# A hybrid decoder layer on eight cores: output weights loaded during attention, two seams reordered, every second tile of x transposed by DMA

## The chip, the cores and the metric

The kernel runs on the 8 cores of one Trainium2 chip. Each core takes 2048 of the 16384 rows of x (a batch element is split over two cores), with its own copy of all weights, and no core talks to another. The metric is the device time in microseconds of the slowest core. A core has five engines that run their own instruction lists and wait for each other on semaphores: PE (matrix products and transposes), ACT, DVE and POOL (element-wise work), and SP, which here only issues DMAs. PE's records also carry its weight loads (PEld). Sixteen DMA engines move data for two queues of this kernel: SP's (called q1, hardware_dynamic, in the profile) and POOL's (q0, software_dynamic), whose loads also cast f32 to bf16.

## The reference, cut to what matters

```python
h = rmsnorm(x, norm_pre)                              # (B, S, 2048)
proj = h @ w_in                                       # 7168 columns: xa ga u v gb q gc
k_m, v_m = split(rmsnorm(mem, mem_norm) @ w_kv)
ya = pool_mixer(xa, pool_w, pool_scale) * silu(ga)    # causal means over 2, 4, 8, 16 rows
yb = spatial_gating(u, layernorm(v), sgu_w, sgu_b) * silu(gb)   # 128 x 128 mixing in chunks
yc = cross_attention(q, k_m, v_m) * silu(gc)          # 4 heads, 256 memory rows
y = concat(rmsnorm(ya), rmsnorm(yb), rmsnorm(yc))     # 3072 columns
x = x + rmsnorm(y @ w_out, norm_post)
```

## The kernel before, in words

The program is one straight line of code. A recording layer (`Prog`) appends every operation to the list of its engine in the order in which the code is written, and derives the waits from the buffers that an operation reads and writes. So the order of the code is the order on each engine, and each engine works its list strictly from the front: an instruction that waits holds up all behind it on that engine, DMA issues on SP and POOL included.

SBUF is cut into 25 pages of 8 KB per partition. A page holds a weight block (1 MB in bf16), a row tile of x in f32, or intermediate values. `pump` loads the next weight blocks of the list `stream` through POOL's queue as far as free pages (`free`) and a cap on blocks in flight allow; `drop` and `wdone` give pages back.

The stages follow each other:

- **V stage.** The 16 row tiles of x (128 rows each) are loaded by SP (`x_load`), normalised (`x_a`: a square with a running sum and a square root on ACT, a reciprocal and a scaling, L394, on DVE), transposed on PE against an identity (`x_pe`: 2 x 8 transposes, L281, and copies out of PSUM on ACT, L408, and DVE, L411), and multiplied with the four blocks of v (`v_mm`: 8 products of 128x512 per call, 32 per tile). `v_ln` then takes the layer norm of v out of PSUM on ACT (L507, L509) and DVE. Products of four tiles fit in PSUM's 8 banks. The first four tiles are interleaved by hand, since the weights are still arriving; tiles 4 to 15 run in a loop in which tile tt's products, tile tt+1's transposes and tile tt+2's `x_a` stand beside each other. `x_dma` transposes through a DMA (`dma_start_transpose`, L417); before, only the 16 halo rows and the memory tokens use it.
- **B stage**, 32 blocks (8 heads x 4 blocks of 512 rows), and **A stage**, 16 blocks (4 groups x 4), in which the keys and values of the memory are computed too. Every finished piece of y goes to DRAM (`y_scr`), and its squares are summed on POOL (L666); `ss_group` turns the last sum of a branch into a row sum by four tiny products on PE (L675). It is put off until `proj` has been called twice more.
- **Attention (C stage)**, 16 blocks n = (head, row block). `c_1a` computes q (32 products), `c_1a_copy` takes it to SBUF, `c_1b` computes scores and the softmax and sends the probabilities through a DMA transpose on SP (L992), `c_2` computes the gate gc (32 products), `c_3` multiplies the transposed probabilities with the values (4 products). In the loop a block runs `c_2(n)`, `c_1a(n+2)`, `c_3(n)`, `c_1b(n+2)`; blocks 14 and 15 have no successor to prepare.
- **Output stage.** For each of 16 row tiles and 4 column strips (`wo_unit`) 24 products, three branches of 8, against the strips of w_out (`wo_load(db)`: three 1 MB blocks by POOL) and against y, which is read back from DRAM (`y_load(tb)`: three 1 MB pages by SP). The first unit stands inside the last attention block, ahead of `c_3(15)`. `gp` is the broadcast row norm_post. Every tile is stored by SP, and `P.barrier()` at the end makes every engine wait for every semaphore.

In the attention loop before the change, `wo_load(0)` comes after block 11, `y_load(0)` and `wo_load(1)` after block 13, `wo_load(2)` after block 14, and norm_post in block 15.

Of the kernel before, what the change touches and what calls it, by code (L numbers as in the profile page):

```python
# [130 lines left out]
NTT = TC // 128  # L131
# [22 lines left out]
def build_program():  # L154
    nc = bass.Bass("TRN2", target_bir_lowering=False)
    P = Prog()
# [290 lines left out]
    for i in range(1, 4):  # L447
        nt_load(i, xrows(i))
    pump(4, waits=[xt_b[2].wtok])
    dma_sp(small[:], small_d, writes=[small_b], sem="d_c0")  # L450
# [82 lines left out]
    x_pe(2)  # L533
    v_mm(2, 0, 0, 0)
    x_pe(3)
    v_mm(3, 0, 0, 0)
    for tt in range(4):
        v_mm(tt, 0, 0, 1)
    x_a(4)
# [5 lines left out]
    vn_b += [nbuf("vn%d" % tt, VN[tt // 4]) for tt in range(NTT)]  # L545
    for kh, part in ((0, 0), (0, 1), (1, 0), (1, 1)):
        for tt in range(3):
            v_mm(tt, 1, kh, part)
            if (kh, part) == (1, 1):
                v_ln(tt)  # L550
    x_pe(4, (7, 7))
    x_a(5)
    v_mm(3, 1, 0)
    v_mm(3, 1, 1)
# [31 lines left out]
    for tt in range(4, NTT):  # L586
        v_mm(tt, 0, 0)
        v_mm(tt, 0, 1)
        if tt + 1 < NTT:
            x_pe(tt + 1)  # L590
        if tt + 2 <= NTT:
            x_a(tt + 2)
        if tt + 2 == NTT:
            x_dma(NTT)
        v_mm(tt, 1, 0)
        v_mm(tt, 1, 1)
        v_ln(tt)
        if tt + 4 <= NTT:
            x_load(tt + 4)
        if tt + 4 > NTT:  # L600
            drop(xt_p[tt % NX])
            if tt == NTT - 1:
                drop(xt_p[0])
            pump(1, cap=8)
        if tt == 5:
            sgu_load()
        if tt == 7:
            sgu_mask()
            pump(2)
        if tt in (8, 9):  # L610
            sgu_bias(tt - 8, v_bank(tt + 3, 1))
# [32 lines left out]
    def finish_y(br, ch, tb, pre_fn, pre_reads):  # L644
# [26 lines left out]
        def ss_group():  # L671
# [7 lines left out]
            P.group("pe", fns, reads=[accl_b], writes=[ssb])  # L679
        pend.append((ss_group, rr["pj"] + 2))  # L680

# [205 lines left out]
    for g in range(4):  # L887
        for tb in range(NTB):
            a_block(g, tb)
            if (g, tb) >= (1, 0) and kvn < 8 and (g < 3 or kvn < 8):  # L890
                if (g * 4 + tb) % 3 != 2 or g == 3:
                    kv_block(kvn)
                    kvn += 1
                    if kvn == 8:
                        drop(memn_p)
            if tb == 3:
                wdone(("xa", g), ("ga", g))
            pump(keep=0, cap=6)
    assert kvn == 8
# [124 lines left out]
    c_setup()  # L1024
    c_1a_copy(0)
    c_1b(0)
    c_1a(1)
    c_1a_copy(1)
    c_1b(1)
    pump(keep=0, cap=6)  # L1030

# [51 lines left out]
    def wo_final(tt, last=False):  # L1083
# [20 lines left out]
        xres.pop(tt)  # L1104

    for n in range(len(blocks)):
        hh, tb = blocks[n]
        c_2(n)
        if n + 1 == len(blocks):
            gp["p"] = dyn()  # L1110
            gp["b"] = nbuf("gpost", gp["p"])
            dma_sp(page_f(gp["p"]), norm_post_d.partition_broadcast(128), writes=[gp["b"]], sem="d_g")
            flush_ss()
            take_orow(0)
            wo_unit(0, 0)
# [8 lines left out]
        if tb == 3:  # L1124
            wdone(("gc", hh))
        if hh < 3:
            pump(keep=0, cap=6)
        if n == 11:
            for db in range(1):
                wo_load(db)  # L1130
        if hh == 3:
            drop(*HT[tb])
            if tb == 1:
                branch_rstd(0)
                y_load(0)
                wo_load(1)
            if tb == 2:
                wo_load(2)
    drop(kv_p, ring_p, acc_p, A0, A0 + 1, PS0, PS1)
# [22 lines left out]
    for tt in range(4, NTT):  # L1162
# [8 lines left out]
        if tt % 4 == 3:  # L1171
            for br in range(3):
                drop(ypage.pop((tt // 4, br))[0])
    P.barrier()

# [83 lines left out]
```

How the kernel before makes its waits and increments, by code:

```python
            def body(eng, lst=lst, own=own, e=e):  # L112
                seen = {}
                for fn, waits, tok in lst:
                    for s, v in waits:
                        if s == own and e == "pe":
                            continue
                        if seen.get(s, 0) >= v:
                            continue
                        eng.wait_ge(sems[s], v)
                        seen[s] = v
                    if fn is None:
                        continue
                    ins = fn(eng)
                    if tok is not None:
                        ins.then_inc(sems[tok[0]], 16 if tok[0] in self.is_dma_sem else 1)
```

## Time and profile before

| what | value |
|---|---|
| median of three runs | 1317.22 us (1316.9 to 1321.84) |
| the profiled execution: its own time | 1316.7 us |
| its span, slowest core (core 6) | 1315.2 us |
| spans of the other cores | 1305.9 to 1314.9 us |
| PE busy on core 6 | 1226.3 us, 93% |
| ACT, DVE, POOL busy | 36%, 37%, 16% |
| mean granted clock of PE on core 6 | 0.973 of 2.4 GHz |
| matrix products in the chain that ended last | 86% of the span |

The span runs from the first to the last instruction of a core; the profiled execution's own time is 1.5 us longer than the span of its slowest core. PE is the busiest engine by far, so a stretch in which it stands still, or works at the lower of its two clocks, is a stretch that the time can lose. All rows below are of core 6 and in microseconds from the start of its span.

### The profile page before, as it was taken

The numbers are of one execution on the slowest core, as the hardware profiler recorded it, in microseconds if no ns is written. First come the engines' busy times: TensorE is split into PE (matmuls) and PEld (weight loads), VectorE is DVE, ScalarE is ACT, GpSimd is POOL, SyncE is SP. The second block draws the span as 40 slices with busy tenths as digits, with TensorE's granted clock in tenths as the row PEclk, the third lists the DMA queues.
The fourth block names the chain that finished last, engine by engine and source line by source line (L and its number), as shares of the span: only waits on it lengthen the run. The fifth ranks groups of instructions, "written<-read, shape, count | busy, mean of one in ns | idle before, by whom it ended". The sixth has DMA issues, their size and how long they took to land.

```text
span 1315.2 us, 17992 instructions; the slowest of 8 cores (1305.9 to 1315.2 us)
## 1 busy us (share of the span) xinstructions
PE 1226.3 (93%) x6208; PEld 583.2 (44%) x6208; DVE 486.6 (37%) x776; ACT 474.0 (36%) x876; POOL 215.3 (16%) x205
## 2 busy tenths in 40 slices
PE   5799999999999999999979999999269999999995
PEld 2345444444444455454534444444124444444442
DVE  4257633332322333444422333333012454443433
ACT  4367633422222222221234555555222222222221
POOL 1000001211211112120110011112122222222221
PEclk9999999999999999998989999999679999999998
DMA  8945323651414243535431331117987291432311
GB/s 189 244 150 162 70 77 72 118 102 38 84 33 77 52 77 74 103 67 104 81 80 33 64 66 38 35 33 131 166 246 186 84 330 67 187 126 103 127 67 65
DMA packets 53052, 138.37 MB, mean 105 GB/s; under 512 B 24897, under 2 KB 37313, under 8 KB 39249
## 3 DMA queue, kind: packets, MB, share of 16 engines
q0 software_dynamic: 7632, 50.86, 22.7%
q1 hardware_dynamic: 45330, 86.36, 20.4%
q8 instruction: 51, 0.84, 0.3%
q14 instruction: 39, 0.32, 0.1%
HBM read 153.39 MB, written 29.36 MB: 139 GB/s over the span
## 4 chain that ended last, share of the span: by engine, by line
PE 87%; DMA 4%; SPq 2%; DVE 2%; ACT 2%; issue 1%; POOL 1%; DVEq 0%; ACTq 0%; POOLq 0%
PE ps L278 86%; SPq L290 2%; DMA mem_pages<-norm_post 2%; DMA mem_pages<-w_pages 1%; DMA mem_pages<-x 1%; PE ps L281 1%; DVE mem_pages L856 1%; ACT mem_pages L983 0%; POOL mem_pages L666 0%; DVE mem_pages L824 0%; ACT mem_pages L509 0%; ACT mem_pages L507 0%; ACT mem_pages L408 0%; ACT L983 0%; POOL accl L666 0%
## 5 line engine op out<-in xcount | busy, mean ns | idle before, releaser
L278 PE MATMUL ps<-mem_pages 128*128 128x512 bf16 (+2 forms) x5760 | 1201.0, 371 | 51.8 <-DMA mem_pages<-y_scr 34.8
L278 PEld LDWEIGHTS ps<-mem_pages 128*128 128x128 bf16 x5760 | 557.3, 98 | 681.6 <-issue 75.2
L666 POOL TENSOR_TENSOR mem_pages<-mem_pages 128x512 f32<-128x512 f32 x72 | 91.1, 1266 | 634.7 <-ACT mem_pages L659 632.4
L653 ACT ACTIVATE mem_pages<-mem_pages,small_c 128x512 bf16<-128x512 f32 x96 | 68.8, 716 | 284.3 <-DVE mem_pages L725 148.6
L1070 DVE SCALAR_TENSOR_TENSOR mem_pages<-ps,stat,mem_pages 128x512 f32<-128x512 f32 x128 | 96.1, 751 | 203.1 <-PE ps L278 182.4
L1078 POOL TENSOR_TENSOR mem_pages<-mem_pages 128x512 f32<-128x512 f32 x64 | 80.9, 1265 | 286.7 <-ACT jk L1075 243.5
L1075 ACT ACTIVATE jk<-mem_pages 128x512 bf16<-128x512 f32 x64 | 40.3, 629 | 219.6 <-DVE mem_pages L1070 219.6
L856 DVE TENSOR_TENSOR mem_pages<-mem_pages 128x526 f32<-128x526 f32 (+3 forms) x80 | 56.0, 700 | 101.5 <-ACT mem_pages L850 96.5
L715 DVE TENSOR_TENSOR mem_pages<-ps,mem_pages 128x512 f32<-128x512 f32 x32 | 22.1, 691 | 141.4 <-PE ps L278 141.4
L701 DVE CAST mem_pages<-ps 128x512 bf16<-128x512 f32 (+1 forms) x24 | 14.4, 602 | 137.7 <-PE ps L278 129.7
L685 ACT ACTIVATE mem_pages<-ps 128x512 f32<-128x512 f32 x96 | 54.6, 591 | 26.4 <-PE ps L278 24.4
L1067 ACT ACTIVATE mem_pages<-ps,stat 128x512 f32<-128x512 f32 x64 | 43.3, 677 | 51.1 <-PE ps L278 38.6
L850 ACT COPY mem_pages<-ps 128x512 f32<-128x512 f32 x32 | 18.7, 586 | 114.6 <-PE ps L278 79.1
L659 ACT ACTIVATE mem_pages<-mem_pages 128x512 f32<-128x512 f32 x96 | 58.8, 613 | 0.0
L293 POOL DMA_DIRECT2D mem_pages<-w_pages x52 | 28.6, 559 | 141.0 <-DVE mem_pages L571 88.0
L394 DVE SCALAR_TENSOR_TENSOR mem_pages<-mem_pages,stat 128x2048 bf16<-128x2048 f32 (+1 forms) x19 | 44.6, 2350 | 2.4 <-DVE stat L257 0.5
L390 ACT ACTIVATE mem_pages<-mem_pages 128x2048 bf16<-128x2048 f32 (+1 forms) x19 | 36.3, 1909 | 20.5 <-DMA mem_pages<-x 20.5
L1098 DVE SCALAR_TENSOR_TENSOR mem_pages<-mem_pages,stat 128x2048 f32<-128x2048 f32 (+1 forms) x19 | 38.2, 2022 | 11.4 <-POOL mem_pages L1078 9.2
L983 ACT ACTIVATE mem_pages<-ps,stat 128x256 f32<-128x256 f32 x64 | 30.3, 473 | 10.2 <-DVE stat L980 4.7
L281 PE MATMUL ps<-ident,mem_pages 128*128 128x128 bf16 x256 | 19.4, 235 | 13.0 <-ACT mem_pages L408 8.4
L257 DVE RECIPROCAL stat<-stat 128x1 f32<-128x1 f32 (+2 forms) x55 | 9.1, 168 | 60.0 <-ACT stat L255 60.0
L824 DVE SCALAR_TENSOR_TENSOR mem_pages<-ps,small_c,mem_pages 128x512 f32<-128x512 f32 x32 | 22.5, 745 | 14.4 <-PE ps L278 14.4
(57 smaller groups left out, 413.0 us busy)
## 6 DMA issues: line engine op xcount, KB each, us to landing
mem_pages<-w_pages POOLq DMA_DIRECT2D x44, 1024.0 KB, 11.2
mem_pages<-x SPq DMA_DIRECT2D x32, 1024.0 KB, 7.4
out<-mem_pages SPq DMA_DIRECT2D x15, 1024.0 KB, 4.8
y_scr<-mem_pages SPq DMA_DIRECT2D x96, 128.0 KB, 2.3
mem_pages<-y_scr SPq DMA_DIRECT2D x12, 1024.0 KB, 19.0
mem_pages<-w_pages POOLq DMA_DIRECT2D x8, 512.0 KB, 17.8
mem_pages<-mem SPq DMA_DIRECT2D x2, 1024.0 KB, 5.4
mem_pages<-mem_norm SPq DMA_DIRECT2D x1, 1024.0 KB
```

The lines of the kernel that those rows point to most:

```text
L278: return lambda e: e.matmul(out, lhsT=lhsT, rhs=rhs, start=start, stop=stop)
L394: P.op("dve", lambda e: e.scalar_tensor_tensor(out=xs, in0=xt, scalar=c, in1=gv, op0=ALU.mult, op1=ALU.mult), reads=[xb, gain["b"], stb], ...
L653: P.op("act", lambda e: e.activation(out=yv, in_=tmp, func=AF.Copy, scale=gbr[:, c:c + 1]), reads=[tmp_b[i], gbr_b], writes=[ring_b[r]])
L659: P.op("act", lambda e: e.activation(out=dst, in_=tmp, func=AF.Square), reads=[tmp_b[i]], writes=[dst_b])
L666: P.op("pool", lambda e: e.tensor_tensor(out=accl_v if last else acc, in0=acc, in1=dst, op=ALU.add), reads=[dst_b, acc_b[tb]], writes=[acc ...
L685: P.op("act", lambda e: e.activation(out=sil_v[i], in_=psb(b), func=AF.Silu), reads=[bank[b]], writes=[sil_b[i]])
L856: P.op("dve", lambda e, o=o, cur=cur, lo=lo, step=step: e.tensor_tensor(out=o[:, lo:528], in0=cur[:, lo:528], in1=cur[:, lo - step:528 - s ...
L1067: P.op("act", lambda e: e.activation(out=ov, in_=psb(bks[0]), func=AF.Identity, scale=sc(rc)), reads=[bank[bks[0]], rbr_b[tb]], writes=[ob ...
L1070: P.op("dve", lambda e, br=br: e.scalar_tensor_tensor(out=ov, in0=psb(bks[br]), scalar=sc(rc + br * 16), in1=ov, op0=ALU.mult, op1=ALU.add ...
L1075: P.op("act", lambda e: e.activation(out=jk_v, in_=ov, func=AF.Square, scale=D ** -0.5, accum_out=sc(so)), reads=[obs[db]], writes=[jk_b, ...
L1078: P.op("pool", lambda e: e.tensor_tensor(out=ov, in0=ov, in1=gv, op=ALU.mult), reads=[obs[db], gp["b"]], writes=[obs[db]])
L1098: P.op("dve", lambda e, o=o, xv=xv: e.scalar_tensor_tensor(out=o, in0=o, scalar=sc(ST_FR + tt), in1=xv, op0=ALU.mult, op1=ALU.add), reads= ...
```

## The change

Six edits, in the order of the program:

1. The first weight blocks are released by the arrival of x tile 1 instead of tile 2; the hand-written order of the first tiles changes (tile 3's transposes one step later, tile 4's transposes ahead of the last quarter of the second half of v instead of behind it, and so ahead of three `v_ln`).
2. Tiles 5, 7, 9, 11, 13 and 15 of x are transposed by DMA (`x_dma`) instead of on PE; x loads are issued two tiles earlier (`x_load(tt + 6)` in tile tt, ahead of that tile's `x_dma`).
3. `ss_group` is put off by three calls of `proj` instead of two.
4. The cap of `pump` is 8 instead of 6 in stages A and C.
5. Between A and C, `c_1a(1)` stands before `c_1b(0)`, and `c_1b(1)` after `c_2(0)`.
6. The loads for the output stage form a queue (`out_q`) that is served after each attention block as soon as the stream of other weights is done and pages are free; and the end waits only on SP, and only for the output stores.

```diff
-    pump(4, waits=[xt_b[2].wtok])
+    pump(4, waits=[xt_b[1].wtok])
...
+    for tt in range(3):
+        v_mm(tt, 0, 0, 1)
     x_pe(3)
-    v_mm(3, 0, 0, 0)
-    for tt in range(4):
-        v_mm(tt, 0, 0, 1)
+    v_mm(3, 0, 0)
     x_a(4)
...
-    for kh, part in ((0, 0), (0, 1), (1, 0), (1, 1)):
+    for kh, part in ((0, 0), (0, 1), (1, 0)):
         for tt in range(3):
             v_mm(tt, 1, kh, part)
-            if (kh, part) == (1, 1):
-                v_ln(tt)
     x_pe(4, (7, 7))
+    for tt in range(3):
+        v_mm(tt, 1, 1, 1)
+        v_ln(tt)
     x_a(5)
+    x_dma(5)
+    x_load(8)
+    x_load(9)
...
-        if tt + 1 < NTT:
+        if tt + 1 < NTT and tt % 2 == 1:
             x_pe(tt + 1)
         if tt + 2 <= NTT:
             x_a(tt + 2)
-        if tt + 2 == NTT:
-            x_dma(NTT)
+            x_load(tt + 6)
+        if tt + 2 <= NTT and (tt % 2 == 1 or tt + 2 == NTT):
+            x_dma(tt + 2)
         v_mm(tt, 1, 0)
         v_mm(tt, 1, 1)
         v_ln(tt)
-        if tt + 4 <= NTT:
-            x_load(tt + 4)
...
-        pend.append((ss_group, rr["pj"] + 2))
+        pend.append((ss_group, rr["pj"] + 3))
...
-            pump(keep=0, cap=6)
+            pump(keep=0, cap=8)
...
     c_1a_copy(0)
+    c_1a(1)
     c_1b(0)
-    c_1a(1)
     c_1a_copy(1)
-    c_1b(1)
-    pump(keep=0, cap=6)
+    pump(keep=0, cap=8)
...
+    out_q = [(3, 0, lambda: wo_load(0)), (3, 0, lambda: wo_load(1)), (3, 0, lambda: wo_load(2)),
+             (3, 13, lambda: y_load(0)), (2, 0, gp_load)]
...
         c_2(n)
+        if n == 0:
+            c_1b(1)
...
-        if hh < 3:
-            pump(keep=0, cap=6)
-        if n == 11:
-            for db in range(1):
-                wo_load(db)
         if hh == 3:
             drop(*HT[tb])
             if tb == 1:
                 branch_rstd(0)
-                y_load(0)
-                wo_load(1)
-            if tb == 2:
-                wo_load(2)
+        pump(keep=0, cap=8)
+        while out_q and snext["i"] == len(stream) and len(free) >= out_q[0][0] and n >= out_q[0][1]:
+            out_q.pop(0)[2]()
...
-    P.barrier()
+    P.lists["sp"].append((None, sorted((s, v) for s, v in P.count.items() if s.startswith("d_o")), None))
```

The lists of three engines show what this moves. On SP, in the V stage, after the loads of the first four tiles (names are those of the tensors: x is the input, w_pages the weight blocks):

```order
-L290 DMA mem_pages<-x 128x2048 x6
+L290 DMA mem_pages<-x 128x2048 x4
+L417 DMA_TRANSPOSE mem_pages<-mem_pages 128x16x128
+L290 DMA mem_pages<-x 128x2048 x4
+L417 DMA_TRANSPOSE mem_pages<-mem_pages 128x16x128
 L290 DMA mem_pages<-sgu_wt 128x1024
 L290 DMA mem_pages<-c_triu 128x128
 L290 DMA mem_pages<-sgu_b 128x1024
-L290 DMA mem_pages<-x 128x2048 x6
+L290 DMA mem_pages<-x 128x2048 x2
+L417 DMA_TRANSPOSE mem_pages<-mem_pages 128x16x128
+L290 DMA mem_pages<-x 128x2048 x2
```

The first transpose is tile 5's; tile 7's stands directly behind the load of tile 11, tile 9's behind that of tile 13 and tile 11's behind that of tile 15. Tiles 13 and 15 have no load of x directly before them.

On PE, from the last block of the A stage to the first attention block, before (L675 is the row sum of a branch, x36 is `c_1a(0)` with four products of the A stage, the rows of x8 are `c_1b(0)` and `c_1b(1)`):

```order
L675 MATMUL ps<-oss,accl 128x1 x4
L278 MATMUL ps<-mem_pages 128x512 x36
L278 MATMUL ps<-mem_pages 128x256 x8
L278 MATMUL ps<-mem_pages 128x512 x32
L278 MATMUL ps<-mem_pages 128x256 x8
L675 MATMUL ps<-oss,accl 128x1 x4
L278 MATMUL ps<-mem_pages 128x512 x68
```

and of the changed kernel, from the same row sum on:

```order
L678 MATMUL ps<-oss,accl 128x1 x4
L278 MATMUL ps<-mem_pages 128x512 x52
L278 MATMUL ps<-mem_pages 128x256 x8
L278 MATMUL ps<-mem_pages 128x512 x16
L678 MATMUL ps<-oss,accl 128x1 x4
L278 MATMUL ps<-mem_pages 128x512 x16
L278 MATMUL ps<-mem_pages 128x256 x8
```

The row sum now comes after the first 16 products of `c_1a(0)`, all of `c_1a(1)` stands ahead of `c_1b(0)`, and the gate's 32 products stand between `c_1b(0)` and `c_1b(1)`.

On POOL, in the attention stage, before (L666 adds a piece's squares, one or two per block; L1078 belongs to the first output unit; each x3 of w_pages is one `wo_load`):

```order
L666 TENSOR_TENSOR mem_pages<-mem_pages 128x512 x16
L293 DMA mem_pages<-w_pages 128x4096 x3
L666 TENSOR_TENSOR mem_pages<-mem_pages 128x512
L666 TENSOR_TENSOR accl<-mem_pages 128x512
L666 TENSOR_TENSOR mem_pages<-mem_pages 128x512
L666 TENSOR_TENSOR accl<-mem_pages 128x512
L293 DMA mem_pages<-w_pages 128x4096 x3
```

and of the changed kernel:

```order
L669 TENSOR_TENSOR mem_pages<-mem_pages 128x512 x2
L293 DMA mem_pages<-w_pages 128x4096 x3
L669 TENSOR_TENSOR mem_pages<-mem_pages 128x512 x10
L293 DMA mem_pages<-w_pages 128x4096 x3
L669 TENSOR_TENSOR mem_pages<-mem_pages 128x512 x9
L669 TENSOR_TENSOR accl<-mem_pages 128x512
L293 DMA mem_pages<-w_pages 128x4096 x3
```

Counted in pieces of y, the three strips are now issued after blocks 1, 7 and 12 instead of after 11, 13 and 14. `y_load(0)` stays after block 13 on SP, and norm_post comes after block 14.

## Rows read from the trace of the kernel before

**Rows 1.** The timeline around the end of attention: start, duration, engine, line, operation.

```profile
905.31 16.81 PE L278 MATMUL ps<-mem_pages 128*128 128x512 bf16 x80
906.39 1.31 SPq L992 DMA_TRANSPOSE mem_pages<-mem_pages  x1
...
922.31 1.76 SPq L992 DMA_TRANSPOSE mem_pages<-mem_pages  x1
...
924.43 12.68 SPq L290 DMA_DIRECT2D mem_pages<-y_scr  x3
...
964.47 13.10 PE L278 MATMUL ps<-mem_pages 128*128 128x512 bf16 x52 [34.79 <-DMA mem_pages<-y_scr]
```

**Rows 2.** Busy time by stretch; the last three columns: granted clock, DMA share, GB/s.

```profile
928.00:930.00 2.00, 1.68 (x12) 0.76 (x10) 0.00 (x0) 0.30 (x1) 2.00 (x3) 1.00 1.04 156
962.00:964.00 2.00, 0.00 (x0) 0.00 (x0) 0.00 (x0) 0.00 (x0) 0.00 (x0) 0.50 1.01 356
```

**Rows 3.** Attention's transposes by line: all 16; block 13's; POOL's issue before it.

```profile
DMA to landing us min/median/max: 3.0/3.1/39.6
...
L992 SPq DMA_TRANSPOSE mem_pages<-mem_pages x1: 1743/1743/1743, 890.6 to 890.6; - x1
DMA to landing us min/median/max: 18.0/18.0/18.0
...
886.19 1.63 POOL L293 DMA_DIRECT2D mem_pages<-w_pages  x3
```

**Rows 4.** V stage: timeline of one tile's transposes and scaling; the chain's pieces.

```profile
90.37 1.06 PE L281 MATMUL ps<-ident,mem_pages 128*128 128x128 bf16 x16
...
94.74 2.35 DVE L394 SCALAR_TENSOR_TENSOR mem_pages<-mem_pages,stat 128x2048 bf16<-128x2048 f32 x1
...
82.73 0.89 PE ps L281 x16
83.63 6.91 PE ps L278 x32
```

**Rows 5.** Line L417; a window of loads alone; POOL's block load; its queue.

```profile
DMA to landing us min/median/max: 2.4/4.2/5.3
...
167.00:168.00 1.00, 1.00 (x7) 0.47 (x5) 0.32 (x2) 0.34 (x2) 0.00 (x0) 1.00 1.01 418
...
137.08 0.53 POOL L293 DMA_DIRECT2D mem_pages<-w_pages  x1 [27.07 <-DVE stat L511]
...
q0 software_dynamic: 7632, 50.86, 22.7%
```

**Rows 6.** The timeline from the first four tiles to tile 6's transposes.

```profile
63.86 1.01 PE L281 MATMUL ps<-ident,mem_pages 128*128 128x128 bf16 x8 [8.45 <-ACT mem_pages L408]
...
65.82 9.11 PE L278 MATMUL ps<-mem_pages 128*128 128x512 bf16 x32 [0.94 <-DVE mem_pages L411]
...
66.38 2.35 DVE L394 SCALAR_TENSOR_TENSOR mem_pages<-mem_pages,stat 128x2048 bf16<-128x2048 f32 x1
...
82.57 1.06 PE L281 MATMUL ps<-ident,mem_pages 128*128 128x128 bf16 x16
```

**Rows 7.** The A stage, group 3's first block: timeline, then the stretch after it.

```profile
600.12 25.05 PE L278 MATMUL ps<-mem_pages 128*128 128x512 bf16 x118 [3.21 <-DMA mem_pages<-w_pages]
...
600.00:620.00 20.00, 19.88 (x95) 10.05 (x96) 6.34 (x12) 4.53 (x8) 3.04 (x3) 0.85 0.55 108
```

**Rows 8.** The timeline from the A stage to attention, PE only.

```profile
668.00 0.25 PE L675 MATMUL ps<-oss,accl 128*128 128x1 bf16 x4 [3.27 <-POOL accl L666]
...
668.23 10.84 PE L278 MATMUL ps<-mem_pages 128*128 128x512 bf16 x36
...
682.69 7.94 PE L278 MATMUL ps<-mem_pages 128*128 128x256 bf16 x40 [3.62 <-ACT mem_pages L699]
...
691.69 1.03 PE L278 MATMUL ps<-mem_pages 128*128 128x256 bf16 x8 [1.06 <-DVE mem_pages L701]
```

**Rows 9.** SP's waits: engine, line, released by: us in total, times, longest.

```profile
SPq L1179 <- PEq L1179: 6.2, 1, 6.2
```

More of the change, by code:

```diff
@@ L1104, in wo_final, with gp_load @@
         xres.pop(tt)
+    def gp_load():
+        gp["p"] = dyn()
+        gp["b"] = nbuf("gpost", gp["p"])
+        dma_sp(page_f(gp["p"]), norm_post_d.partition_broadcast(128), writes=[gp["b"]], sem="d_g")
+    out_q = [(3, 0, lambda: wo_load(0)), (3, 0, lambda: wo_load(1)), (3, 0, lambda: wo_load(2)),
+             (3, 13, lambda: y_load(0)), (2, 0, gp_load)]
     for n in range(len(blocks)):
@@ L1108, in build_program @@
         c_2(n)
+        if n == 0:
+            c_1b(1)
         if n + 1 == len(blocks):
-            gp["p"] = dyn()
-            gp["b"] = nbuf("gpost", gp["p"])
-            dma_sp(page_f(gp["p"]), norm_post_d.partition_broadcast(128), writes=[gp["b"]], sem="d_g")
             flush_ss()
@@ L1134, in build_program @@
                 branch_rstd(0)
-                y_load(0)
-                wo_load(1)
-            if tb == 2:
-                wo_load(2)
+        pump(keep=0, cap=8)
+        while out_q and snext["i"] == len(stream) and len(free) >= out_q[0][0] and n >= out_q[0][1]:
+            out_q.pop(0)[2]()
+    assert not out_q
     drop(kv_p, ring_p, acc_p, A0, A0 + 1, PS0, PS1)
```

## The prediction

> **What bounds the kernel now.** I first read the page's busy shares (PE 93%, the table above), then the timeline of PE with the idle time ahead of each row, stage by stage, and only then transfers and waits. Since PE is nearly always at work, a change can gain only where PE stands still, works at its lower clock, or does work that is not products. Four places show that.
>
> The largest is the last attention block. PE ends the gate of block 15 and stands for 34.79 us until the first page set of y is back [rows 1]. The set is issued at 924.43, but SP's issue takes 12.68 us, and ahead of it stands the transpose of block 15's probabilities, issued at 922.31. All attention transposes but a few land 3.1 us after their issue; the longest takes 39.6 us, and block 13's, issued 4.4 us after three weight pages on POOL's queue, 18.0 us [rows 3]. At 928 to 930 the DMA engines are full and move only 156 GB/s; with y alone, at 962 to 964, they move 356 [rows 2]. So the transpose starves beside six weight pages, and y behind it in SP's queue.
>
> The second place is the seam between stages A and C: PE waits 3.27, 3.62 and 1.06 us, and 36 products take 10.84 us behind the first of these waits [rows 8]. The third is a 3.21 us wait for a weight block in stage A, with a granted clock of 0.85 over the 20 us behind it [rows 7]. The fourth is the start: 8.45 us for a copy on ACT, then 9.11 us for 32 products [rows 6]. Elsewhere 32 products take 6.91 us, 0.216 us each, and a tile's 16 transposes 0.89 us [rows 4]. Last, SP waits 6.2 us at the end for PE's own final wait [rows 9].
>
> **Edit 6, output seam: -36.7.** The strips of w_out now go out after blocks 1, 7 and 12, so nothing of POOL's stands beside the transpose of block 15 or beside `y_load(0)`. y is issued at the same place, 924.4 [rows 1]; 3 MB at 356 to 418 GB/s [rows 2, 5] land 7.5 to 9 us later, about 934. The gate ends at 964.47 - 34.79 = 929.7 in the old timeline and at 932.8 with the delay of the next term. The third branch is needed 16 products (3.46 us) later, at 936.3, and the pages come in order of branches, so I book no wait. Gone are the 34.79 us and the slow products behind: 52 take 13.10 us, at 0.216 they take 11.23, so 1.87.
>
> **Edit 6, block 14's transpose: +3.1.** The third strip now stands ahead of the transpose of block 14 just as the first stood ahead of block 13's, 886.19 against 890.6 [rows 3]. Issued at 906.39 and landing after 18.0 us, it is there at 924.4. Its 4 products begin in the old timeline at 905.31 + 16.81 = 922.12 less 4 x 0.216, 921.26 [rows 1]. The bounds are 0 (landing after 3.1) and +25 (39.6, beside six pages); three pages stand there, so 18.0 is nearest. Beside the first two strips I book 0: there the next blocks still carry the 32 products of a later `c_1a`, 6.9 us more than the last two blocks do, and block 13's 18 us made PE wait nowhere in the old timeline.
>
> **Edit 6, the end: -6.2.** SP no longer waits for PE to pass its list of waits [rows 9]. Bounds are -3 (the store's own completion takes part of it) and -7.5.
>
> **Edits 3 and 5, seam A to C: -11.0.** The row sum now has 16 more products ahead of it (3.5 us at 0.216, against a wait of 3.27), the scores of block 0 have the 32 of `c_1a(1)` ahead of them (6.9 against 3.62), those of block 1 the gate (6.9 against 1.06). All three waits go, and with them the slow stretch: 10.84 - 36 x 0.216 = 3.06 [rows 8]. Sum 3.27 + 3.62 + 1.06 + 3.06. The cover is thinnest at the row sum: if POOL is late as much as before plus 0.3, a few tenths return.
>
> **Edit 4: -6.2.** With a cap of 8 the last group's blocks go out about two A blocks earlier; the wait of 3.21 goes, and the clock's share, 20 x 0.15 = 3.0 [rows 7]. Bounds 0 and -6.2.
>
> **Edits 1 and 2, V stage: +9.5.** Earlier weights at the start are booked at nothing: the first tiles also wait for x, ACT and DVE. Bounds are 0 and -2.
>
> *Tile 5.* Now PE starts tile 6's transposes at 82.57. Tile 4's copy no longer stands behind three `v_ln`, but tile 5's scaling does; it ended at 66.38 + 2.35 = 68.7 [rows 6], I take 68.2. A DMA transpose lands after 2.4 to 5.3, median 4.2 us [rows 5], so products of tile 5 begin at 72.5, tile 6's transposes half a tile (3.45) later, 76.0; the wait ahead leaves PE slow, for which I take the 9.11 - 7.07 = 2.0 that the row behind the present wait shows, where 7.07 is 32 products and some 0.2 of a gap [rows 6]. That is 78.1: -4.5, bounds -7 and 0.
>
> *Tiles 7, 9, 11: +5.0.* Each DMA tile takes 0.89 us of transposes off PE. But look when its input is ready. The loop computes tile 8's transposes, then tile 9's scaling beside them; the scaling ends 94.74 + 2.35 - 90.37 = 6.7 us after those transposes begin [rows 4], and with the issue it is 7.1. Tile 9's products are due 0.89 + 3.45 + 6.91 = 11.25 after the same point, and 7.1 + 4.2 = 11.3: no slack at all. And in SP's list these three transposes stand directly behind a 1 MB load of x, which waits for the same scaling (the old tile's page). 1.05 MB at 418 GB/s [rows 5] are 2.5 us, so the tile is there at 13.8. From transposes to transposes two tiles then take 13.8 + 3.45 = 17.25 us, against 2 x 7.80 = 15.6: +1.65 each, three times. Bounds: -0.9 each (not held up by the load) and about +13 (a landing of 18, below).
>
> *Tile 13: +7.9.* It has no load ahead, but in this stretch POOL loads weight blocks as tiles are finished with (one such load is at 137.08) [rows 5]. POOL's queue took 22.7% of 16 engines over 1315.2 us for 50.86 MB, 6.2 us of all engines for each 1.05 MB. Two blocks coincide with the transpose: alone it is there at 11.3, behind two shares at about 22. I take 20, near block 13's row: 20 + 3.45 - 15.6 = 7.9, bounds -0.9 and +10. Tile 15 has neither: -0.9. *Clock:* stalls of 2 to 8 us may leave PE slow. I add 2 for all; bounds 0 and 12, six tiles at 2.0.
>
> The Trainium skill speaks to the two transposes beside weight pages ("DMA: Bandwidth & Descriptors", section on queues, rings and completion order): every DMA engine takes turns between queue rows packet by packet, and a ring is consumed in its own order. The trace agrees, with 3.1 alone, 18.0 beside three pages and 39.6 beside six. If the engines shared by bytes instead, the terms +3.1 and +7.9 would be near nothing and the sum about 1259.
>
> **The sum.** V: -4.5 + 5.0 + 7.9 - 0.9 + 2 = +9.5. All: 9.5 - 6.2 - 11.0 + 3.1 - 36.7 - 6.2 = -47.5. From 1316.7 that is 1269.2; the median of the runs is 0.5 above the profiled execution, so 1270.
>
> **The rivals.** *A, transposes of x on time.* If an x transpose overlaps the load ahead of it, or lands in under 4 us, and weight pages miss tile 13, V is -4.5 for tile 5 and -0.9 for each of five, -9, and the time 1251. For it: attention's transposes land in 3.1. Against: the halo's and memory tokens' are as long as x's and take 4.2.
>
> *B, y still late.* `y_load(0)` keeps its place in SP's list. If its issue takes 12.68 us again for itself (937.1) and the last page comes at 156 GB/s (6.7 us), it lands at 943.8, 7.5 after it is due, and 1.5 of clock with it: 1279. Against it: the transpose ahead is now free.
>
> *C, the clock.* If each V wait leaves PE at the lower of its levels for a tile, as at 65.82, the bound of 12 holds: ten more than booked, and tiles 13 or 14 some us later: 1283.
>
> *D, slower.* If every transpose of x takes 18 us, as block 13's did, because other transfers (x, POOL's weights) always stand beside it, a pair is 25.1 + 3.45 = 28.6 instead of 15.6, +13 for tiles 7 to 13, and about as much for 5 and 15 over my terms: V about +74, all else -57.0, 1334. It decides from a landing of about 15 us on, where six tiles at their landing less some 5 use up the 57. Against: through most of the stage one weight block at a time is loaded, not three.
>
> *E, no gain.* If the starved transpose of block 15 is late for another reason than weights, 36.7 do not come: 1307.
>
> **How the numbers follow.** The forecast has 0.55, A 0.17, B 0.12, C 0.10, D 0.03, E 0.03. The likeliest case's own range, from tile 13's and block 14's bounds, is 1259 to 1281. For 8 in 10, the range takes in most of A (to 1253) and reaches past C for its bounds (1290). A measurement of this kernel tells from no change about 0.5%, 6.6 us: faster is below 1310.6. D is not, E is so near that I count half of it: 0.95 faster, 0.02 same, 0.03 slower.
>
> **What would show it.** In the trace after: PE's waits for a DMA transpose before the products of tiles 7, 9 and 11, of some 2.5 us, and a longer one at 13; none ahead of 15. Stage A's and the seam's waits gone, and PE at its full clock there. In attention one wait of about 3 us ahead of `c_3(14)`, and none for y. SP's wait at the end gone. I am wrong if x's transposes land in other times than 4 us plus the load ahead, if y's pages need over 12 us alone, or if the clock falls where I have no stall.

## The result, and the profile after

| | before | changed |
|---|---|---|
| median of 6 runs | 1317.58 us | 1308.49 us |
| ratio, with its 95% interval | | 0.9907 (0.9879 to 0.9934) |
| forecast | | 1270 (1253 to 1290) |
| the profiled execution: its own time | 1316.7 us | 1301.74 us |
| spans of the cores in it | 1305.9 to 1315.2 us | 1282.8 to 1300.1 us |
| PE busy on the slowest core | 1226.3 us, 93% | 1221.5 us, 94% |

One execution of the changed kernel, 1332.8 us, was in a slower state that some executions of any kernel show (the cores of one die at a lower granted clock), and such executions are left out of every ratio and of every time given for a run below. The other five lie between 1301.74 and 1308.92, with a median of 1308.19. The kernel became faster by 0.9% where 3.6% was forecast, and the time lies outside the range.

The slowest core is now core 4. The terms were worked out on core 6, so core 6 is read first. PE's timeline of the changed kernel, V stage, core 6 (start, duration, engine, line, operation, in brackets the idle time ahead and what ended it):

```profile
72.17 6.29 PE L278 MATMUL ps<-mem_pages 128*128 128x512 bf16 x16 [7.34 <-DMA mem_pages<-mem_pages]
78.30 1.06 PE L281 MATMUL ps<-ident,mem_pages 128*128 128x128 bf16 x16
...
92.82 3.61 PE L278 MATMUL ps<-mem_pages 128*128 128x512 bf16 x15 [3.10 <-DMA mem_pages<-mem_pages]
96.27 1.06 PE L281 MATMUL ps<-ident,mem_pages 128*128 128x128 bf16 x16
...
115.51 5.11 PE L278 MATMUL ps<-mem_pages 128*128 128x512 bf16 x16 [7.60 <-DMA mem_pages<-mem_pages]
120.46 1.06 PE L281 MATMUL ps<-ident,mem_pages 128*128 128x128 bf16 x16
...
135.20 5.30 PE L278 MATMUL ps<-mem_pages 128*128 128x512 bf16 x16 [3.10 <-DMA mem_pages<-mem_pages]
140.33 1.06 PE L281 MATMUL ps<-ident,mem_pages 128*128 128x128 bf16 x16
...
171.54 6.10 PE L278 MATMUL ps<-mem_pages 128*128 128x512 bf16 x16 [19.79 <-DMA mem_pages<-mem_pages]
177.48 1.06 PE L281 MATMUL ps<-ident,mem_pages 128*128 128x128 bf16 x16
```

The rows of L281 are the transposes of tiles 6, 8, 10, 12 and 14; the waits stand before the products of tiles 5, 7, 9, 11 and 13, all for a DMA transpose. None stands before tile 15. A pair of tiles took 15.6 us before [rows 4] (15.82 where the gating's bias adds four small products), and now 17.97, 24.19, 19.87 and 37.15. The 16 products behind a wait take 5.1 to 6.3 us in all rows but one, against 3.61: the granted clock over these rows is 0.55 to 0.69, partly or wholly the lower of PE's two levels, and 1.00 in the row of 3.61. The landings (time from a transfer's issue to its arrival) of the transposes of tiles 7, 9, 11 and 13 on core 6 (line L417, one window for each):

```profile
DMA to landing us min/median/max: 7.2/7.2/7.2
...
DMA to landing us min/median/max: 11.9/11.9/11.9
...
DMA to landing us min/median/max: 7.4/7.4/7.4
...
DMA to landing us min/median/max: 23.9/23.9/23.9
```

Before the change the three transposes of the same line took 2.4 to 5.3, median 4.2 [rows 5]. Two stretches of the timeline of SP and POOL on core 6 show what stood beside those of tiles 9 and 13:

```profile
103.07 0.33 SPq L290 DMA_DIRECT2D mem_pages<-x  x1
103.45 5.22 SPq L417 DMA_TRANSPOSE mem_pages<-mem_pages  x1
107.57 0.53 POOL L293 DMA_DIRECT2D mem_pages<-w_pages  x1 [90.70 <-DVE stat L257]
...
147.55 38.72 SPq L417 DMA_TRANSPOSE mem_pages<-mem_pages  x2
147.59 0.53 POOL L293 DMA_DIRECT2D mem_pages<-w_pages  x1 [39.49 <-DVE stat L511]
153.72 0.53 POOL L293 DMA_DIRECT2D mem_pages<-w_pages  x1 [5.59 <-DVE mem_pages L394]
```

Tile 9's has the load of x ahead and a weight block 4.1 us behind its issue. Tile 13's, the first of the two in its row (the second is tile 15's), has one block with it and the next 6.2 us later. While PE waits for tile 13 the DMA engines are full and move little, and PE's granted clock is 0.50, the lower of its levels (the same stretch by window; the last columns are granted clock, DMA share and GB/s):

```profile
160.00:171.00 11.00, 0.00 (x0) 0.00 (x0) 0.00 (x0) 0.00 (x0) 0.00 (x0) 0.50 1.04 67
```

Behind the V stage, on core 6, this is what is left of PE's waits (rows of A to C and of the last blocks, against [rows 1, 8]):

```profile
713.32 8.80 PE L278 MATMUL ps<-mem_pages 128*128 128x256 bf16 x43 [0.96 <-DVE mem_pages L704]
722.68 200.88 PE L278 MATMUL ps<-mem_pages 128*128 128x256 bf16 x949 [0.55 <-DVE mem_pages L704]
...
941.01 6.16 PE L278 MATMUL ps<-mem_pages 128*128 128x512 bf16 x19 [5.02 <-DMA mem_pages<-mem_pages]
...
955.01 7.93 PE L278 MATMUL ps<-mem_pages 128*128 128x512 bf16 x35 [0.73 <-DMA mem_pages<-y_scr]
```

The 34.79 us for y are 0.73, the wait in stage A is gone, the seam's 7.95 are 1.51, and the one of 5.02 ahead of `c_3(14)` is new, its transpose landing 19.7 us after its issue. By the same points of the program on core 6, with what was forecast:

| step | forecast | measured, core 6 |
|---|---|---|
| to tile 6's transposes | -4.5 | 78.30 - 82.57 = -4.3 |
| waits for tiles 7, 9, 11 | +5.0 | 2.4 + 6.9 + 2.4 = +11.6 |
| wait for tile 13 | +7.9 | 171.54 - 140.33 + 3.45 - 15.6 = +19.1 |
| lower clock behind the waits | +2 | 1.5 + 1.7 + 2.5 = +5.7 |
| tile 15 | -0.9 | -0.9 |
| **V stage** | **+9.5** | **+31.2** |
| stage A | -6.2 | 246.95 - 253.15 = -6.2 |
| A to C and attention up to block 13 | -11.0 | 263.45 - 273.69 = -10.2 |
| last blocks and output seam | +3.1 - 36.7 = -33.6 | -29.9 |
| output stage and end | -6.2 | 329.66 - 337.22 = -7.6 |
| span | -47.5 | 1292.5 - 1315.2 = -22.7 |

The waits are those of the issue-to-product distances, 14.5, 19.2, 14.7 and 31.2 us from the even tile's transposes, plus 3.45 (half a tile's products at full clock) and less the old pair; what a pair took above that is the clock. The two middle rows run between row sums of finished branches, the last but one is measured net of the 3.45 us by which edit 3 moves the row sum. Each of the other steps is within 4 us of the forecast. On the slowest core, 4, the V stage is longer still: the same row of tile 13 reads

```profile
180.83 5.25 PE L278 MATMUL ps<-mem_pages 128*128 128x512 bf16 x16 [24.50 <-DMA mem_pages<-mem_pages]
```

and the stage as a whole is 42.3 us longer there than before (25.7 to 42.3 over the cores). Tile 13's transpose landed after 30.0, 19.1, 27.9, 19.1, 28.6, 18.9, 23.9 and 18.5 us on cores 0 to 7. In this execution the slowest core is one of those in which it took long; of the other executions only the spans are known.

### The profile page after: what moved, and what is told of

It is laid out like the page before. It is cut to its first block, busy times and chain, and to the rows that moved or that the text cites. A ratio compares the mean times of both kernels' runs of the same rounds, so it can differ in the third digit from the quotient of the medians.

```text
span 1300.1 us, 17570 instructions; the slowest of 8 cores (1282.8 to 1300.1 us)
## 1 busy us (share of the span) xinstructions
PE 1221.5 (94%) x6112; PEld 577.6 (44%) x6112; DVE 483.3 (37%) x770; ACT 468.0 (36%) x870; POOL 215.8 (17%) x205
## 3 DMA queue, kind: packets, MB, share of 16 engines
q1 hardware_dynamic: 57810, 89.50, 22.4%
q0 software_dynamic: 7632, 50.86, 21.7%
## 4 chain that ended last, share of the span: by engine, by line
PE 84%; DMA 8%; ACT 3%; DVE 3%; issue 1%; SPq 0%; DVEq 0%; POOLq 0%; POOL 0%; ACTq 0%
PE ps L278 83%; DMA mem_pages<-mem_pages 6%; DMA mem_pages<-x 2%; ACT mem_pages L390 1%; DVE mem_pages L394 1%; DMA mem_pages<-w_pages 1%; DVE mem_pages L1100 0%; ACT mem_pages L986 0%; PE ps L281 0%; ACT mem_pages L509 0%; ACT mem_pages L507 0%; ACT L986 0%; DVE stat L981 0%; ACT mem_pages L408 0%; DVE mem_pages L991 0%
## 5 line engine op out<-in xcount | busy, mean ns | idle before, releaser
L688 ACT ACTIVATE mem_pages<-ps 128x512 f32<-128x512 f32 x96 | 54.5, 590 | 26.8 <-PE ps L278 18.0
L853 ACT COPY mem_pages<-ps 128x512 f32<-128x512 f32 x32 | 18.7, 585 | 113.2 <-PE ps L278 72.1
L293 POOL DMA_DIRECT2D mem_pages<-w_pages x52 | 28.6, 560 | 170.9 <-DVE stat L257 93.4
L408 ACT COPY mem_pages<-ps 128x1024 bf16<-128x1024 bf16 x10 | 10.1, 1008 | 69.0 <-PE ps L281 69.0
L411 DVE COPY mem_pages<-ps 128x1024 bf16<-128x1024 bf16 x10 | 6.9, 690 | 57.9 <-PE ps L281 57.9
```

The source lines that it names most:

```text
L688: P.op("act", lambda e: e.activation(out=sil_v[i], in_=psb(b), func=AF.Silu), reads=[bank[b]], writes=[sil_b[i]])
```

## The experiments

The theory: the V stage's loss is in the transposes' landing, through two causes, a load of x directly ahead in SP's queue and weight blocks of POOL's queue at the same time. The rivals: the transposes are slow by themselves; the order against the load does not matter, since both share the engines; or other edits (earlier x loads, larger caps) slow the stage. Ratios are to the kernel before on the same chip, whose median was 1322.0 us beside runs 1 to 4, 1320.0 beside 5 to 8, 1320.5 beside 9 to 11 and 1321.1 beside 12.

**1. The transpose ahead of the load.**

```diff
-            x_load(tt + 6)
         if tt + 2 <= NTT and (tt % 2 == 1 or tt + 2 == NTT):
             x_dma(tt + 2)
+        if tt + 2 <= NTT:
+            x_load(tt + 6)
```

> The changed kernel, but in the loop of the V stage each DMA transpose of x stands ahead of the load of x that stood ahead of it. Theory (tiles 7, 9 and 11 are late because a 1 MB load of x is directly ahead in SP's queue): they landed 8.3, 12.7 and 7.6 us after their issue on the slowest core and should now land about 5 us after it, as tile 5 did; the pairs of tiles that took 20.75, 26.42 and 18.35 us come to 15.6 to 16.2, some 17 us less, about 1288 us (ratio 0.978). Tile 13's wait of 24.5 us stays. Rival 1 (the load now directly behind shares the DMA engines with the transpose, so order does not matter): landings of 7 to 9 us as now, time 1302 to 1309 (0.991). Rival 2 (tile 9 is late through the weight block issued 4 us behind it): tile 9 keeps 12 us, gain about 8, 1297.

Measured: 1286.07 us, 0.9749 (0.969 to 0.9807), an interval clear of the changed kernel's 0.9907 but wide. Landings of tiles 7, 9, 11 and 13 on core 6:

```profile
DMA to landing us min/median/max: 4.5/4.5/4.5
...
DMA to landing us min/median/max: 5.8/5.8/5.8
...
DMA to landing us min/median/max: 6.7/6.7/6.7
...
DMA to landing us min/median/max: 29.9/29.9/29.9
```

The order matters, as the theory had it. Tile 9's block, still issued 4.5 us behind the transpose, finds it nearly done: 5.8 with the block and no load ahead, 7.2 and 7.4 for tiles 7 and 11 with a load ahead and no block, and 11.9 with both. Tile 13's wait stays: its transpose landed after 18.7 to 22.4 us on four cores and 29.8 to 37.7 on the other four.

**2. The weights behind tile 13.** (`load_w` also passes `waits` on for these blocks.)

```diff
-            pump(1, cap=8)
+            pump(1, cap=8, waits=[hT_b[2 * tt - 13][0].wtok] if tt < 15 else [])
```

> The changed kernel, but the weight block that POOL issued together with the DMA transpose of tile 13 waits until that transpose has landed, and the next block until that of tile 15 has. Theory (tile 13's transpose starves beside two weight blocks): it landed 28.6 us after its issue on the slowest core, 18.5 to 30 over the cores, and should now land after about 5; the wait of 24.5 us before its products becomes 0 to 1, that of c_3(14) and of tiles 7, 9, 11 stay; the time comes to about 1279 us (ratio 0.971). Rival 1 (a transpose of 0.5 MB is slow this late in the stage for a reason of its own, such as the place it writes to): it keeps about 20 to 30 us, 1302 to 1309. Rival 2 (the later weights are then missed at the start of the B stage): the wait moves to the first products of the B stage, gain under 10.

Measured: 1281.17 us, 0.9691 (0.9664 to 0.9719). On core 6 tile 13's transpose and the row behind it:

```profile
DMA to landing us min/median/max: 4.3/4.3/4.3
```

```profile
152.67 3.61 PE L278 MATMUL ps<-mem_pages 128*128 128x512 bf16 x16 [0.20 <-DMA mem_pages<-mem_pages]
```

Over the cores it lands after 4.3 to 5.1 us where it took 18.5 to 30.0, the products behind run at full clock, and no wait appears at the start of the B stage. The transpose is not slow by itself. Tile 9's, untouched here, took 16.9 and 18.8 us on cores 3 and 4 and 11.0 to 12.7 on the others.

**3. Both, and tile 9's block held back too.** The edits of 1 and 2, and

```diff
-            pump(2)
+            pump(2, waits=[hT_b[9][0].wtok])
```

> Both edits together, and the block issued behind tile 9's transpose waits for that transpose too. Theory: all six transposes land about 5 us after their issue, pairs take 15.6 to 16.2 us, and the time is that of the forecast's rival with transposes of x on time, plus a little: about 1262 us (ratio 0.958). If the two causes overlap less than additively (a load pushed back now meets a weight block), 1270 to 1280.

Measured: 1273.27 us, 0.9637 (0.9609 to 0.9666), short of the 0.958. It lies in the second range of the expectation, but not for the reason given there. A wait had moved to tile 11 (core 6):

```profile
108.18 1.14 POOL L293 DMA_DIRECT2D mem_pages<-w_pages  x2 [90.77 <-DMA mem_pages<-mem_pages]
118.03 11.51 SPq L417 DMA_TRANSPOSE mem_pages<-mem_pages  x1
```

```profile
131.96 6.53 PE L278 MATMUL ps<-mem_pages 128*128 128x512 bf16 x16 [9.09 <-DMA mem_pages<-mem_pages]
```

The edit had held back two blocks, not one: in the changed kernel the first of them goes out with the first weights. Now both were issued when tile 9's transpose had landed, 9.9 us ahead of tile 11's. That they are what delayed it is what run 6 tests.

**4. All tiles on PE**, the other edits kept.

```diff
-    x_dma(5)
...
-        if tt + 1 < NTT and tt % 2 == 1:
+        if tt + 1 < NTT:
...
-        if tt + 2 <= NTT and (tt % 2 == 1 or tt + 2 == NTT):
+        if tt + 2 == NTT:
```

> The changed kernel with the odd tiles 5 to 15 transposed on PE again as before the change (x loads stay two tiles earlier). This measures the other edits without the DMA transposes. The forecast's other terms sum to -57.0 us from 1316.7, 1260; the new order at tile 4 may keep some of its own 4.5, so about 1256 to 1260 us (ratio 0.955). By the theory the V stage loses over 30 us through the DMA transposes, and six tiles at 0.89 us on PE cost only 5.3, so this beats the changed kernel by 3 to 4% and is level with the run that has both repairs. Rival (other edits, such as the earlier x loads and the larger caps, are what slows the V stage): the V stage stays 20 us or more longer than before the change, 1280 or above.

Measured: 1263.7 us, 0.9556 (0.9533 to 0.9578). The ratio is worth 58 us, 4.1 of them in the V stage on core 6, so that some 54 are left for the forecast's other terms, which sum to 57. Of the V stage's loss nothing is left without the DMA transposes, although the earlier x loads and the larger caps stay.

**5. One weight block beside tile 13.** As 2, but only the second block waits.

```diff
-            pump(1, cap=8)
+            pump(1, cap=8, waits=[hT_b[15][0].wtok] if tt == 14 else [])
```

> The changed kernel, with one weight block beside tile 13's transpose instead of two: the first is issued with it as before, the second waits until tile 15's transpose has landed. With none beside it the transpose landed 4.3 to 4.5 us after its issue, with two 18.5 to 30. Theory A (the wait is the engines' time for the blocks beside it, 6.2 us each, as the prediction worked it out): about 10.6 us. Theory B (the pair costs in proportion to the blocks, half of the excess of the two): about 12 to 17 us over the cores, so that one block costs more than its own 6.2 us of engine time. Rival (only the second block, issued 6 us into the transpose, does the harm): under 8 us.

Measured: 1286.97 us in a single execution. The landing on core 6, and the row that waits:

```profile
DMA to landing us min/median/max: 11.3/11.3/11.3
```

```profile
159.44 5.88 PE L278 MATMUL ps<-mem_pages 128*128 128x512 bf16 x16 [7.28 <-DMA mem_pages<-mem_pages]
```

10.9 to 12.0 us over the cores: one block costs 6.5 to 7.6 above the 4.4 alone, a little more than its own 6.2 us of all engines, nearest to theory A. Two blocks at that price give some 18.5, which is what the quicker cores showed (18.5 to 19.1); the other four took 5 to 12 us more.

**6. Both, mended.** As 3, with

```diff
-            pump(2, waits=[hT_b[9][0].wtok])
+            pump(1)
+            pump(1, waits=[hT_b[9][0].wtok])
```

> As the third run, but the first of the two blocks that its wait on tile 9 held back is issued early again as in the changed kernel, so that only the second waits for tile 9's transpose. Theory: the third run's wait of 8 to 9.4 us at tile 11 came from these two blocks beside its transpose (it landed after 12.9 and 13.8 us on the two cores looked at); it falls to 0 to 1, and the time to about 1265 us in the terms of the first runs (ratio 0.957), level with the run that has all transposes on PE (0.956). Rival (tile 11 is late through the x load issued behind tile 9's transpose): its wait stays at 8 to 9, ratio 0.964.

Measured: 1263.25 us, 0.9572 (0.9552 to 0.9591). On core 6 PE waits 2.15 us ahead of tile 11, not run 3's 9.09, though more than the 0 to 1 expected, and 0.3 ahead of tiles 9 and 13. With both causes taken away, the V stage's loss is gone with the transposes still on the DMA: the stage is 1.8 us shorter than before on core 6, and between 4.8 shorter and 1.8 longer over the cores.

**7 and 8. The third strip of w_out behind y**, to take the wait ahead of `c_3(14)` away; run 7 on top of 6, run 8 on top of 4.

```diff
-    out_q = [(3, 0, lambda: wo_load(0)), (3, 0, lambda: wo_load(1)), (3, 0, lambda: wo_load(2)),
-             (3, 13, lambda: y_load(0)), (2, 0, gp_load)]
+    out_q = [(3, 0, lambda: wo_load(0)), (3, 0, lambda: wo_load(1)), (3, 13, lambda: y_load(0)),
+             (3, 0, lambda: wo_load(2, [ypage[(0, br)][1].wtok for br in range(3)])), (2, 0, gp_load)]
```

> As the run before, and the third strip of w_out is loaded after block 13 once y's first pages have landed, instead of after block 12. Theory: the 3.7 to 7.3 us that PE waited ahead of c_3(14), and 1.9 us of lower clock behind it, come from that strip beside block 14's transpose; they go, and y is not late: 6 to 7 us less than the run before, ratio 0.952. Rival (the wait moves to the output stage, where the strip is needed some 40 us later): same ratio as the run before, with a wait for a weight block in the output stage.

> The changed kernel with all transposes of x but the halo's on PE, and the third strip of w_out loaded after y's first pages as in the run before. From the fourth run's ratio of 0.956 less 6 to 7 us: 0.951. Against the run before it tells whether the DMA transposes, on time, gain anything over PE: six tiles at 0.89 us are 5.3 us at most, and what is left of waits at tiles 5 to 15 takes part of it; I expect the two within 0.4% of each other.

Measured: 1285.16 us, 0.9734 (0.9713 to 0.9754), and 1285.3 us, 0.9738 (0.9717 to 0.976): both some 22 us above the runs that they stand on, though the wait ahead of `c_3(14)` is gone. The timeline of run 8, core 0:

```profile
919.88 1.64 POOL L293 DMA_DIRECT2D mem_pages<-w_pages  x3 [22.21 <-DMA mem_pages<-y_scr]
921.51 1.30 POOL L668 TENSOR_TENSOR mem_pages<-mem_pages 128x512 f32<-128x512 f32 x1
922.96 1.26 POOL L668 TENSOR_TENSOR accl<-mem_pages 128x512 bf16<-128x512 f32 x1
924.36 0.25 PE L677 MATMUL ps<-oss,accl 128*128 128x1 bf16 x4 [15.49 <-POOL accl L668]
...
954.08 0.69 ACT L1068 ACTIVATE mem_pages<-ps,stat 128x512 f32<-128x512 f32 x1 [18.75 <-DMA y_scr<-mem_pages]
...
954.91 5.27 PE L278 MATMUL ps<-mem_pages 128*128 128x512 bf16 x16 [10.39 <-ACT mem_pages L1068]
```

POOL stood 22.21 us at the head of its list, waiting for y, with block 14's sums behind it; PE's row sum needs those. That is one wait of PE, 10.2 to 16.5 us over the cores of the two runs. The last two rows show another: ACT's first step for the next output unit (L1068) waits for the last stores of y, which landed 13.0 and 19.0 us after their issue, where run 4's took some 3.0, and PE waits 10.39 behind ACT (8 to 11 us on all cores of both runs but two). Neither expectation had looked at what is queued behind the wait, or at what else moves beside the late strip.

**9. The V stage alone.** The kernel before with edits 1 and 2 and none of the others, that is with the first part of the change's diff, from `pump(4, ...)` to

```diff
-        if tt + 4 <= NTT:
-            x_load(tt + 4)
```

> The kernel before with the V stage of the changed one (edits 1 and 2), all other edits undone. In the changed kernel the V stage was 31 us (core 6) to 42 us (core 4) longer than before, and the two runs with every other edit and the V stage on time stood near 0.956. Theory (the two add up): 30 to 42 us slower than before on each core, the slowest at about 1350 to 1358 us, ratio 1.028. Rival (the later stages absorb a part, since their loads then have more time): ratio 1.01 to 1.02.

Measured: 1357.82 us, 1.0287 (1.0252 to 1.0322). The slowest core's span is 1354.2 against 1315.2. It is the 1.028 of the theory: the stages add up, and the later ones give back nothing that this measurement shows.

**10 and 11. The strip after block 14, and after block 15**, with no wait of its own, on top of 4.

```diff
-    out_q = [(3, 0, lambda: wo_load(0)), (3, 0, lambda: wo_load(1)), (3, 0, lambda: wo_load(2)),
-             (3, 13, lambda: y_load(0)), (2, 0, gp_load)]
+    out_q = [(3, 0, lambda: wo_load(0)), (3, 0, lambda: wo_load(1)), (3, 13, lambda: y_load(0)),
+             (2, 0, gp_load), (3, 14, lambda: wo_load(2))]
```

(15 in place of 14 in run 11.)

> All transposes of x but the halo's on PE; y's first pages ahead of the third strip, and the strip after block 14 with no wait of its own. Theory (what cost 20 us in the two runs before was POOL: its load stood at the head of its list waiting for y, with the sums behind it that PE's row sum needs): no wait of PE for POOL's sums, none ahead of c_3(14) (6 to 8 us with the clock), but the strip's pages run beside y's, which is due some 10 us after its issue: a wait for y of 2 to 8 us. Ratio 0.952 to 0.957. Rival (it is the late strip itself that cost 20 us): 0.97.

> As the run before, with the third strip after block 15, together with the fourth. Theory: neither block 14's transpose nor y has weights beside it: 6 to 7 us below the fourth run's 0.956, so 0.951, and a wait in the output stage only if the strip, issued some 15 us after y, is not there 41 us after the first unit. Rival: it is late there, a wait of 5 to 15 us for a weight block: 0.956 to 0.962.

Measured: 1286.15 us, 0.9726 (0.9692 to 0.976), and 1261.47 us, 0.9545 (0.9525 to 0.9565). Run 10 came out where the rival had it, 0.97: without the wait at the head of POOL's list, a strip at this place still costs some 22 us over run 4. On core 6 y is late beside the strip, and more than expected:

```profile
919.94 10.37 PE L278 MATMUL ps<-mem_pages 128*128 128x512 bf16 x36 [6.21 <-DMA mem_pages<-y_scr]
933.04 0.24 PE L677 MATMUL ps<-oss,accl 128*128 128x1 bf16 x4 [2.73 <-POOL accl L668]
...
952.29 8.05 PE L278 MATMUL ps<-mem_pages 128*128 128x512 bf16 x29 [12.06 <-ACT mem_pages L1068]
```

The 12.06 are the second wait of runs 7 and 8 again: ACT waited 23.83 us for the last stores of y, which landed 18.3 and 24.1 us after their issue. At this size it stands on cores 5 and 6 only; on the others PE waits 11.0 to 16.4 us for y and the row sum, where run 4 has waits of 3.9 to 8.0 in all around this place. So POOL's wait explains a part of what runs 7 and 8 lost, and not the whole. In run 11 the stores land after 3.0 and 3.4 us again (core 6), and no wait for the strip is longer than 0.9 us. The wait ahead of `c_3(14)` is gone, but y's pages now make PE wait 2.53 and 1.66 on core 6, so that little is won over run 4 where 0.951 was expected, and the intervals overlap.

**12. Runs 6 and 11 together**: the diffs of 6, and on top of them that of 11.

```diff
+             (2, 0, gp_load), (3, 15, lambda: wo_load(2))]
```

> The mended DMA transposes of the sixth run together with the third strip after block 15 of the run before. If DMA transposes that land in time are worth what PE no longer does (six tiles at 0.89 us, less the waits of 0.3 to 2.4 us left at tiles 9 to 13), it lies 1 to 3 us below the run before, ratio 0.952 to 0.954. Rival (no worth that can be measured): 0.954 to 0.957, its interval over that of the run before.

Measured: 1261.3 us, 0.9543 (0.9522 to 0.9563), not to be told from run 11. So it is the rival: transposes by DMA in time are worth no more than PE's, as far as this measurement tells. Runs 4, 6, 11 and 12, at 0.954 to 0.957, are 4.3 to 4.6% below the kernel before, and some 3.6% below the changed one (0.955 / 0.9907).

## Why the prediction was wrong

**The direction held, and the mechanism but for tile 9; the size of one stage did not.** Of the 47.5 us the forecast booked on core 6, 22.7 came, and 21.7 of the missing 24.8 are in the V stage. Run 4 shows that without the DMA transposes the sum of the other terms comes out within some 3 us.

**The step that failed is tile 13: +7.9**, which measured +19.1 on core 6 and 4.7 more on core 4 (180.83 - 144.92 from tile 12's transposes, against 31.2), before the clock. I saw the two weight blocks and named the starving, took "alone it is there at 11.3, behind two shares at about 22", and called +10 the upper bound. Two shares of 6.2 behind 11.3 are 23.7 and not 22, so the sum as it stands already gives +11.6, above that bound. The first share was nearly right (run 5: 6.5 to 7.6). But the transpose was there 31.2 us after the even tile's, not at 20: I had taken 20 from block 13's row, 18.0 beside three blocks, as the nearest, and that transpose is half as large (1024 columns of 128 rows against 2048). The bound should have gone at least to the 39.6 us that the same rows held; run 1 has a landing of 37.7 beside the two blocks. The likeliest case's own upper end, 1281, does not follow from the two bounds it names either: +10 and +25 in place of +7.9 and +3.1 give 1294. Run 2 shows the cause, and that it was the largest one.

**Tiles 7, 9, 11: +5.0 measured +11.6**, and 5 of the 6.6 are tile 9's. For tiles 7 and 11 the products stood at 14.5 and 14.7 us, against the 13.8 worked out. For tile 9 I looked for weight blocks only where tiles are finished with, and missed the one that the masking step frees: held up by the load, the transpose came to move when this block did. Run 1 took the load away and with it nearly all of this.

**The clock: +2 measured +5.7**, inside its bounds of 0 and 12, which are so wide that this says little.

**The slowest core** was taken to stay alike. In the profiled execution the V stage's loss runs from 25.7 to 42.3 us over the cores, and the metric takes the slowest core: V is +42.3 on core 4.

**What held.** Tile 5 (-4.3: its products begin at 72.17 where 72.5 was worked out, although run 4, with the tile on PE, has -4.1, so that the new order brings as much without the DMA), stage A (-6.2, on core 6; on core 4 it is -2.1, since its wait there was shorter), the seam (-10.2), y's 34.79 us, and tile 15. The wait ahead of `c_3(14)` came as forecast, 19.7 us of landing against 18.0; with its own 1.9 us of lower clock it costs 6.9 instead of 3.1. That run 11 gained little by removing it also shows that y, issued where it was, has no more than a few us to spare: rival B had a grain in it. The end gave 7.6, past my bound of 7.5. The Trainium skill's rule in "DMA: Bandwidth & Descriptors" (section on queues, rings and completion order), that engines take turns between rows by packet, agrees with run 5 (11.3 beside one block, 4.3 alone) and run 1 (a ring keeps its order); the sum by sharing in bytes, 1259, is refuted. It does not account for two blocks: 4.4 and twice 6.2 are 16.8, and 18.5 to 30.0 were measured.

**What stays open.** Why two blocks cost 14 us on four cores and 19 to 26 on the others, when one costs 7 on all in run 5. No run took the second block's time of issue apart from the first's. Which four cores they are has a pattern (last section), and what lies behind it no run shows.

## What to carry to other kernels

Work that moves from a busy engine to a DMA queue is priced by its landing at the very place: list what stands ahead in its own queue and what the other queues move in those microseconds, and take a case of the same size. A repair is then a matter of order: a transpose ahead of a load, a weight load behind a transpose. A wait added to a load holds up everything behind it in that engine's list (22.21 us at the head of POOL's in run 8), so list that first; and ask what small stores and transposes the load will then run beside (run 10).

## What was not expected of the hardware

Beside two weight blocks a 0.5 MB transpose took 18.5 to 19.1 us on four cores and 23.9 to 30.0 on the other four, in one execution of the same program, and while PE waited for it on core 6 the DMA engines were full (share 1.04) at 67 GB/s, where loads alone moved 418 [rows 5]. Which cores it hit follows a pattern: of each pair of neighbours, 0 and 1, 2 and 3, 4 and 5, 6 and 7, one core has the long landing and the other the short one, here and in the traces of runs 1 and 9, which keep the two blocks (18.7 to 37.7 and 19.1 to 26.8). The spans say the same without a trace. In each of the five executions that count, the four longest cores are one of each pair, 4 to 22 us above the neighbour, and which of the two it is changes: the slowest cores were 4, 6, 5, 0 and 1. The kernel before shows this too, in all 32 of its executions that the ratios of the runs rest on. What the two cores of a pair have in common no run tested.
